# A one-core decoder layer: heads of a pair scored one after the other instead of interleaved

### Which function is being tuned?

```python
h = modulate(x, norm1_g, shift1, scale1)
q, k, v, qi, ki, wi, u_pool, g_attn, g_pool = split_cols(h @ w_in, IN_SIZES)
q, k = rms_norm(q, q_norm_g), rms_norm(k, k_norm_g)          # 8 heads of 64
# indexer: 4 heads of 64, one key vector; the 128 best causal keys of each query
iscore = sum_h relu(qi_h @ ki.T) * wi_h
sel = top_k(where(causal, iscore, -inf), 128)
# attention over the selected keys, with a penalty for distance
s = q_h @ k_h.T / 8 - slope_h * distance      # -inf where not selected
attn_h = softmax(s) @ v_h
merged = sigmoid(g_attn) * (attn @ w_attn_br) + sigmoid(g_pool) * (pool(u_pool) @ w_pool_br)
x = x + gate1 * (merged @ w_out)
x = x + gate2 * conv_ffn(modulate(x, norm2_g, shift2, scale2), w_up, conv_w, conv_b, w_down)
```

### What was edited?

`step_of` takes the steps head by head, the odd head of a pair first (1, 0, 3, 2, ...), all four blocks of a head in a row. The scores of a step are three matmuls in the step's own slot, in bank SC[t % 2], and wait for the reading of the step two before. The indexer's dots are issued one step at a time, behind each half of the high part and each half of the low part of a product. The products with V of an odd head use the 128 columns of both heads as weights, and the even head's, which come second, write the upper 64 partitions of the bank again; the two heads of a pair so share a bank, with the odd head's result on partitions 64 to 127. A finished pair is drained once, 128x512, instead of twice 64x512.

```diff
 def step_of(t):
-    pair, r = divmod(t, 2 * NT)
-    return 2 * pair + r % 2, ORDER[r // 2]
+    return t // NT ^ 1, ORDER[t % NT]
...
             for t in range(SLOTS):
-                if finished(t) is not None:
-                    m, e = finished(t)
-                    act.wait_ge(pv_ok, t - 3)
-                    me.did(act.activation(qT[e * HD:(e + 1) * HD, 0, m, :], HEADS[e][0:HD, :], ACT.Copy), head_hi)
+                if t >= 11 and t % (2 * NT) == 3:
+
+                    m = t // (2 * NT) - 1
+                    act.wait_ge(pv_ok, 2 * NT * (m + 1))
+                    me.did(act.activation(qT[:, 0, m, :], HEADS[m % 2][:, :], ACT.Copy), pair_hi)
...
-            def index_dots(n):
-
+            def index_dot(n):
                 i, h = n // IH + 1, n % IH
                 if n == 0:
                     await_drained(pe, ("kw", 0))
-                else:
-                    pe.wait_ge(i_relu, n)
+                if n >= 2:
+                    pe.wait_ge(i_relu, n - 1)
+                r = slice((h % 2) * HD, (h % 2 + 1) * HD)
                 for a, b in THREE:
-                    for e in range(2):
-                        r = slice(e * HD, (e + 1) * HD)
-                        mm = pe.matmul(SC[e][:, 0:(i + 1) * P], qiT[r, a, h // 2, i * P:(i + 1) * P],
-                                       kiT[r, b, 0:(i + 1) * P], start=(a, b) == (0, 0), stop=a == 1)
-                        if a == 1:
-                            mm.then_inc(i_dot, 1)
+                    mm = pe.matmul(SC[n % 2][:, 0:(i + 1) * P], qiT[r, a, h // 2, i * P:(i + 1) * P],
+                                   kiT[r, b, 0:(i + 1) * P], start=(a, b) == (0, 0), stop=a == 1)
+                mm.then_inc(i_dot, 1)
...
-                    high_products(sch.unit["q", n], bank(("q", n)), hT)
-                    index_dots(index_steps(n)[0])
-                    low_products(sch.unit["q", n], bank(("q", n)), hT)
-                    index_dots(index_steps(n)[2])
+                    halves_of(high_products, ("q", n), index_steps(n)[:2])
+                    halves_of(low_products, ("q", n), index_steps(n)[2:])
...
-                if t < STEPS and t % 2 == 0:
-
+                if t < STEPS:
                     h, i = step_of(t)
+                    r = slice((h % 2) * HD, (h % 2 + 1) * HD)
...
-                        pe.wait_ge(logit_ok, t)
+                        pe.wait_ge(logit_ok, t - 1)
                     for a, b in THREE:
-                        for e in range(2):
-                            r = slice(e * HD, (e + 1) * HD)
-                            mm = pe.matmul(SC[e][:, 0:(i + 1) * P], qT[r, a, h // 2, i * P:(i + 1) * P],
-                                           kT[r, b, h // 2, 0:(i + 1) * P], start=(a, b) == (0, 0), stop=a == 1)
-                            if a == 1:
-                                mm.then_inc(score, 1)
+                        mm = pe.matmul(SC[t % 2][:, 0:(i + 1) * P], qT[r, a, h // 2, i * P:(i + 1) * P],
+                                       kT[r, b, h // 2, 0:(i + 1) * P], start=(a, b) == (0, 0), stop=a == 1)
+                    mm.then_inc(score, 1)
...
                     for j in range(i + 1):
                         for a, b in THREE:
-                            mm = pe.matmul(HEADS[h % 2][0:HD, i * P:(i + 1) * P], vS[:, j, a, h, :],
+                            v = vS[:, j, a, 2 * pair:2 * pair + 2, :].rearrange("p h d -> p (h d)")
+                            mm = pe.matmul(HEADS[pair % 2][0:m, i * P:(i + 1) * P], v[:, 0:m],
                                            pT[:, (t - 1) % 2, b, j * P:(j + 1) * P],
                                            start=j == 0 and (a, b) == (0, 0), stop=j == i and a == 1)
```

More of the change, by code:

```diff
@@ L22 @@
 KF = FF // P
+NPAIR = H // 2
 WINDOWS = (2, 4, 8, 16)
@@ L71, in step_of @@
 def step_of(t):
-    pair, r = divmod(t, 2 * NT)
-    return 2 * pair + r % 2, ORDER[r // 2]
-def finished(t):
-    pair, e = divmod(t - 2 * NT - 2, 2 * NT)
-    return (pair, e) if pair >= 0 and e < 2 else None
+    return t // NT ^ 1, ORDER[t % NT]
 def filler(t):
@@ L402, in build_layer @@
         pv_ok = sem("pv_ok")
-        head_hi = sem("head_hi")
-        head_lo = sem("head_lo")
+        pair_hi = sem("pair_hi")
+        pair_lo = sem("pair_lo")
         m_ok = sem("m_ok")
@@ L1270, in _ @@
                     low_of(pT[:, t % 2, 1, 0:n], PT[t % 2][:, 0:n], pT[:, t % 2, 0, 0:n], pt_lo)
-                if finished(t) is not None:
-                    m, e = finished(t)
-                    r = slice(e * HD, (e + 1) * HD)
-                    dve.wait_ge(head_hi, 2 * m + e + 1)
-                    low_of(qT[r, 1, m, :], HEADS[e][0:HD, :], qT[r, 0, m, :], head_lo)
+                if t >= 11 and t % (2 * NT) == 3:
+                    m = t // (2 * NT) - 1
+                    dve.wait_ge(pair_hi, m + 1)
+                    low_of(qT[:, 1, m, :], HEADS[m % 2][:, :], qT[:, 0, m, :], pair_lo)
                 if t and filler(t - 1)[1] == "low" and filler(t - 1)[0][0] == "pb":
@@ L1521, in squares, with halves_of @@
                 mm.then_inc(sq_used, 1)
+            def halves_of(products, name, steps):
+                for n in range(2):
+                    products(sch.unit[name], bank(name), hT, ks=range(n * KD // 2, (n + 1) * KD // 2))
+                    index_dot(steps[n])
             for n in range(KA):
@@ L1583, in _ @@
             for t in range(SLOTS):
-                if t < STEPS and t % 2 == 0:
+                if t < STEPS:
                     h, i = step_of(t)
+                    r = slice((h % 2) * HD, (h % 2 + 1) * HD)
                     if t % (2 * NT) == 0:
                         pe.wait_ge(k_lo, h // 2 + 1)
-                    if t == 0:
-                        pe.wait_ge(kn_ok, 2)
+                    if t < 2:
+                        pe.wait_ge(kn_ok, t + 1)
                     else:
-                        pe.wait_ge(logit_ok, t)
+                        pe.wait_ge(logit_ok, t - 1)
                     for a, b in THREE:
-                        for e in range(2):
-                            r = slice(e * HD, (e + 1) * HD)
-                            mm = pe.matmul(SC[e][:, 0:(i + 1) * P], qT[r, a, h // 2, i * P:(i + 1) * P],
-                                           kT[r, b, h // 2, 0:(i + 1) * P], start=(a, b) == (0, 0), stop=a == 1)
-                            if a == 1:
-                                mm.then_inc(score, 1)
+                        mm = pe.matmul(SC[t % 2][:, 0:(i + 1) * P], qT[r, a, h // 2, i * P:(i + 1) * P],
+                                       kT[r, b, h // 2, 0:(i + 1) * P], start=(a, b) == (0, 0), stop=a == 1)
+                    mm.then_inc(score, 1)
                 if 2 <= t < STEPS + 2:
@@ L1619, in _ @@
                     pe.wait_ge(pt_lo, t - 2)
[L1622 to L1626, removed]
+                    pair, m = h // 2, P if h % 2 else HD
+                    if (t - 3) % (2 * NT) == 0:
+                        if pair == 1:
+                            who, n = drained_count[max(k for k in range(sch.chunk[FILLERS[0]]) if sch.bank[k] == 2)]
+                            pe.wait_ge(drained[who], n)
+                        if pair > 1:
+                            pe.wait_ge(pair_lo, pair - 1)
                     for j in range(i + 1):
                         for a, b in THREE:
-                            mm = pe.matmul(HEADS[h % 2][0:HD, i * P:(i + 1) * P], vS[:, j, a, h, :],
+                            v = vS[:, j, a, 2 * pair:2 * pair + 2, :].rearrange("p h d -> p (h d)")
+                            mm = pe.matmul(HEADS[pair % 2][0:m, i * P:(i + 1) * P], v[:, 0:m],
                                            pT[:, (t - 1) % 2, b, j * P:(j + 1) * P],
@@ L1633, in _ @@
             mod_columns(2)
-            pe.wait_ge(head_lo, H)
+            pe.wait_ge(pair_lo, NPAIR)
             for m in range(0, KD, 2):
```

### What does the profiler show before the change?

One profiled execution on the slowest core, in us unless ns is written; L12 is line 12 of the kernel. 1 busy time (PEld: TensorE's weight loads), 2 busy tenths in 40 slices (PEclk: granted clock), 3 DMA queues, 4 the chain that ended last, 5 costly groups with the idle time before them and its releaser, 6 DMA issues.

```text
span 778.5 us, 9535 instructions
## 1 busy us (share of the span) xinstructions
PE 746.8 (96%) x3618; PEld 603.0 (77%) x3618; DVE 375.8 (48%) x682; ACT 308.2 (40%) x496; POOL 354.1 (45%) x187
## 2 busy tenths in 40 slices
PE   4889999999989999989999999999999999999998
PEld 2367788787768788868877888888888888888886
DVE  2572599954656873558537435555443433000000
ACT  4244432446666753332326343444343443122121
POOL 1135268437556573454642444434343444444250
PEclk9979999999999999999999999999999999999999
DMA  8933113131053343546555432333233321232301
GB/s 325 366 111 109 55 56 107 55 109 54 2 165 105 109 163 108 195 138 206 165 178 187 122 106 72 94 109 109 63 100 109 108 94 60 91 108 95 123 27 55
DMA packets 94461, 91.72 MB, mean 118 GB/s; under 512 B 2003, under 2 KB 85711, under 8 KB 94415
## 3 DMA queue, kind: packets, MB, share of 16 engines
q1 hardware_dynamic: 92239, 82.71, 33.5%
q10 hardware_dynamic: 2176, 8.39, 3.2%
HBM read 89.00 MB, written 2.10 MB: 117 GB/s over the span
## 4 chain that ended last, share of the span: by engine, by line
PE 81%; DVE 10%; issue 3%; DMA 2%; ACT 2%; SPq 2%; ACTq 0%; DVEq 0%
PE bank L1374 48%; PE bank L1383 24%; DVE work L1158 2%; DVE top L1155 2%; PE bank L1405 2%; DMA ada<-in_w_ada_dram 2%; PE bank L1464 1%; DVE prob L1265 1%; PE bank L1410 1%; SPq L514 1%; PE bank L1629 1%; PE bank L1608 1%; DVE logit L1254 1%; PE bank L1519 1%; PE bank L1596 1%
## 5 line engine op out<-in xcount | busy, mean ns | idle before, releaser
L589 POOL TENSOR_TENSOR wsplit<-stage,wsplit 128x1024 fp32r<-128x1024 f32 (+2 forms) x127 | 288.5, 2276 | 368.6 <-ACT wsplit L700 368.5
L1374 PE MATMUL bank<-hT,wsplit 128*128 128x512 f32 x1200 | 286.9, 391 | 0.0
L1374 PEld LDWEIGHTS bank<-hT,wsplit 128*128 128x128 f32 x1200 | 223.9, 188 | 46.2
L700 ACT ACTIVATE wsplit<-stage 128x1024 fp32r<-128x1024 f32 (+2 forms) x127 | 125.5, 991 | 310.7 <-PE bank L1383 295.0
L1383 PE MATMUL bank<-hT,wsplit 128*128 128x512 f32 x600 | 150.0, 392 | 0.0
L1383 PEld LDWEIGHTS bank<-hT,wsplit 128*128 128x128 f32 x600 | 111.6, 188 | 23.8 <-issue 0.6
L1374 PE MATMUL bank<-guT,wsplit 128*128 128x512 f32 x352 | 84.0, 390 | 0.0
L1374 PEld LDWEIGHTS bank<-guT,wsplit 128*128 128x128 f32 x352 | 65.8, 188 | 13.5
L1336 DVE SCALAR_TENSOR_TENSOR yb<-bank,conv,yb 128x511 f32<-128x511 f32 (+1 forms) x44 | 33.0, 749 | 65.6 <-ACT yb L969 64.8
L1336 DVE SCALAR_TENSOR_TENSOR ya<-bank,conv,ya 128x511 f32<-128x511 f32 (+1 forms) x44 | 33.0, 750 | 60.4 <-ACT ya L969 59.6
L1361 DVE SCALAR_TENSOR_TENSOR xT<-bank,mod,xT 128x512 f32<-128x512 f32 x8 | 6.0, 751 | 111.5 <-PE bank L1383 111.5
(11 more groups left out here) (182 smaller groups left out, 806.8 us busy)
## 6 DMA issues: line engine op xcount, KB each, us to landing
stage<-in_w_up_dram SPq DMA_DIRECT2D x44, 512.0 KB, 5.0
stage<-in_w_in_dram SPq DMA_DIRECT2D x17, 1024.0 KB, 5.0
ada_mid<-in_w_ada_dram ACTq DMA_DIRECT2D x8, 1024.0 KB, 5.4
stage<-in_w_down_dram SPq DMA_DIRECT2D x8, 1024.0 KB, 5.3
ada<-in_w_ada_dram SPq DMA_DIRECT2D x7, 1024.0 KB, 12.5
stage<-in_w_ada_dram SPq DMA_DIRECT2D x4, 1024.0 KB, 5.4
stage<-in_w_out_dram SPq DMA_DIRECT2D x4, 1024.0 KB, 7.1
ada_last<-in_w_ada_dram SPq DMA_DIRECT2D x4, 1024.0 KB, 8.4
```

What stands on the lines that cost most here:

```text
L589: pool.tensor_tensor(unit_split(n, 1), unit_source(n), unit_split(n, 0).bitcast(F32), ALU.subtract).then_inc(low, 1)
L700: me.did(act.activation(unit_split(n, 0), unit_source(n), ACT.Copy), high)
L1374: pe.matmul(out_bank[:, :], hi[:, k, :], rhs[:, part, k0 + k, :], start=first and k == 0 and part == 0, stop=False)
```

### What were the times without the change?

| | |
|---|---|
| median of 3 runs | 781.17 us (780.26 to 781.64) |
| the profiled execution | 780.26 us |
| its span in the trace | 778.5 us |
| PE busy in the span | 746.8 us (96%) |
| the indexer's stretch, 66.80 to 91.90 us | 25.10 us |
| the attention loop, 180.53 to 301.74 us | 121.21 us, of it PE busy 115.09 |

### What was predicted before the run?

The prediction took TensorE (PE), busy 96% of the span, as the bound. 12.5 + 5.6 + 6.0 - 4.1 = 20.0 us gave 800.3 from the profiled execution or 801.2 from the median; it took 800.7 us, range 792.8 to 806.5.

### Faster or slower?

New time over old: 1.0227, so slower.

The changed kernel took 799.01 us (median of 4 runs, 798.09 to 799.55) against 780.71 for the kernel before in the same session: ratio 1.0227, 95% interval [1.0206, 1.0248], 18.3 us slower. The forecast was 800.7 us and +20.0; the time lies in the range, and the direction and the mechanism are as forecast. Three terms were somewhat off and one side effect was missed, and all of these misses point the same way: the change cost less than forecast.

What follows compares the result with a forecast made beforehand.

Steps and rivals of the forecast that it cites:

- Part 1: Attention loop: scores one head at a time make 16 extra groups of three on PE, each with entry and exit, +12.5 us.
- Part 2: Indexer's stretch: single dots make 12 groups of three from 6 of six, +5.6 us, lower bound 3.0.
- Part 3: Attention times V: odd heads load 128-column weights instead of 64 in 120 matmuls, +6.0 us.
- 120 x 0.05: V products of odd heads: each of 120 matmuls costs 0.05 us more with 128-column weights, +6.0 us.
- The rival by which 128 columns load in no more time than 64: V products: fast load makes 128-column weights cost no more, 6.0 us fall away, 794.7 us; within a rival of chance 0.12.
- Part 4: Drains of the heads: fewer, larger copies on ACT and subtractions on DVE, off PE's path, only shortening ACT and DVE.
- Part 5: PE's waits in the attention loop: longer slots absorb idle, 2.0 of 6.1 us stay, -4.1 us; bounds -6.1 and +3.
- four short slots with 0.5 us each stay: Attention loop slots 7, 15, 23, 27: cover for DVE's chain is 0.5 us too little, so 2.0 us of idle stay.
- Rival B: Attention loop: PE's waits for DVE stay (804.8 us) or grow by 3 (807.8 us); chance 0.13.
- rival C: Added PE work is cheaper: groups cost bare matmuls (793.0), 128-column V loads are free (794.7), both 787.0 us; chance 0.12.
- Rival D: Scores and dots: row halves never overlapped, so parts 1 and 2 are nearly 0; 780.6 or 774.6 us; chance 0.04.

Runs made afterwards that it cites:

- the indexer's runs: Indexer dots issued singly in the kernel before: 785.15 us; dots in interleaved pairs again in the changed kernel: 792.89 us.

### Why was the prediction right, and where it missed?

The loop's 12.25 us can be followed through three of these kernels: 121.21, with single scores 129.22 (+8.0), with the new order 127.81 (-1.4), with 128-column weights 133.46 (+5.65).

**Part 1, scores: +12.5 forecast, 12.3 to 12.4 measured.** Single scores raise PE's busy time by 11.8 us in the old order of steps and by 126.57 - 115.09 = 11.5 in the new. The forecast looks 0.7 to 1.0 too high against that, but the busy count is what is off: it counts PE busy until the modelled end of a matmul and so takes in the beginning of each wait, and the kernel before has more waits. Added up over PE's timeline from start to start, with a group's usual length where PE waits behind it, PE's work in the loop is 114.0 us before, 126.5 with single scores in the old order and 126.3 in the new. The mechanism (a group of three takes what six took, 16 more of them, each with an entry) is in the rows to 0.01 us. One slip: the rows give 0.73 us for six of 384 columns, 199.85 - 199.12, not 0.72; it moves no sum by 0.1.

**Part 2, dots: +5.6 forecast, 5.59 measured.** Both halves of it hold too: 3.05 for the lost overlap (3.0 in the prediction's lower bound) and 2.54 for the groups (2.6). The forecast left out what came behind it, -0.69 us. Before, PE waited there for DVE at a transpose of V:

```profile
PE bank L1540 <- DVE vS L1116: 0.8, 1, 0.8
```

and now 0.2. DVE's rounds of the selection, which stand ahead of the part of V that PE waits for, began 96.02 - 91.88 = 4.1 us behind the last dots' stretch, and now begin 101.27 - 98.39 = 2.9 us behind it, since the last piece of work is one step's dots and no longer two's. The first rounds in the kernel before and in the changed one:

```profile
96.02 1.48 DVE L1155 MAX8 top<-iscore 128x8 f32<-128x256 f32 x3
```

```profile
101.27 1.48 DVE L1150 MAX8 top<-iscore 128x8 f32<-128x256 f32 x3
```

That the 0.7 us come with the indexer's part is shown by both its runs; that they come by DVE's earlier start is read from these rows and was not tested apart.

**Part 3, V products: +6.0 forecast, 5.3 to 5.4 measured** by busy time in two pairs of kernels, 5.5 to 5.7 from start to start. The step "120 x 0.05" is over by up to a tenth. Twelve cost 0.57 more, not 0.60, and three cost 288.02 - 287.65 = 0.37 us against 0.27, so 0.03 each. Both fit 0.05 for every matmul of a group but the first, 104 of the 120: 104 x 0.052 = 5.4 us. That the first one's load is covered by what runs ahead of it is my reading of this and was not tested.

```profile
287.65 0.44 PE L1625 MATMUL bank<-pT,vS 128*128 128x128 f32 x3
288.02 0.55 PE L1589 MATMUL bank<-kT,qT 64*128 64x128 f32 x3
```

The rival by which 128 columns load in no more time than 64, and this part is 0, is out: with nothing changed but the column count and the partitions that the drain reads, +4.0 us (ratio 1.0052 [1.0035, 1.0068]).

**Part 4, drains.** Nothing to see, as said: DVE has 4 and ACT 4 instructions less.

**Part 5, waits: -4.1 forecast, -4.6 measured** by the idle time in the stage tables (6.12 to 1.51 us), and -5.8 from start to start (7.2 to 1.4). This is the term that was off most. Its first half, 6.1 us of idle, came from the busy count, which leaves out 1.1 us of the nine waits. In its second half the step "four short slots with 0.5 us each stay" was wrong: of slots 7, 15, 23 and 27 one kept a wait of 1.4 us and the others none. The chain from DVE's reading of a score to the normalised probabilities, 2.65 us in the prediction, takes 3.35 in slot 15 and 2.20 in slot 27, where GpSimd works beside the multiply, 1.52 in slot 7, where GpSimd ends during it, and 1.26 in slot 23, where it stands still. In all nine rows of this loop in which the multiply took over 1.2 us GpSimd was at work; no run here changes GpSimd's work alone.

Rival B did not come, though one line looks like it: DVE does wait for the scores in most slots now (34.0 us in 20 waits, where it was 9.2 in 5), but that is DVE's slack and not PE's loss. Read as a cause, that line would have misled.

```profile
DVE logit L1249 <- PE bank L1589: 34.0, 20, 3.8
```

**Sum.** 11.5 + 5.4 of busy time in the loop, less 4.6, plus 5.6, less 0.7: 17.2 us, for which the timed runs gave 18.3 (from the ratio's interval, 16.1 to 19.4). By starts it is 12.3 + 5.7 - 5.8 in the loop, the same 12.2. The forecast of 20.0 was 2.8 over the sum of the stretches, and by starts the largest piece of that is the waits: 1.7 from them, 0.7 from the missed side effect, 0.3 from part 3 and 0.2 from part 1, each rounded.

**The range** was open at its lower end for rival C, cheaper PE work. Its first half (single groups cost only the bare matmuls) falls with the indexer's runs (0.42 us for each extra group beyond the lost overlap), its second with the 128-column run. Rival D is excluded by the dots on one half: without different halves six matmuls of 512 columns take 1.58 us.

### What carries over to other kernels?

Matmuls with 64 rows are half price only if work for the other 64 rows stands close behind; splitting such a pair to smooth a schedule costs a whole group again, here 0.5 to 0.9 us, plus 0.1 us of entry, and the smoother order was worth 1.4 us against 11.8. Read a group's price from the start of its neighbour, and test "do they overlap?" by putting both on the same half: that needs no change of schedule. When PE is the engine without slack, an added microsecond costs between half (while there are waits to fill) and all of itself, so the same edit has two prices. Add up waits from start to start before using them as a term: a busy count leaves out the first part of each.

### What was not expected of the hardware?

The two halves of the rows run side by side even when a half's three matmuls are issued in a block ahead of the other's: 0.74 us for six of 384 columns, 0.73 interleaved, and 781.2 against 779.9 us with an interval that holds 1. And a matmul's modelled end, 0.39 us behind its start at a pitch of 0.23 for 512 columns, hides the beginning of a wait from the busy count, 0.06 to 0.24 us in the nine waits of the loop before. PE's timeline of the kernel before in slot 14 shows it:

```profile
226.51 0.44 PE L1608 MATMUL bank<-ident,prob 128*128 128x128 f32 x2
228.01 2.11 PE L1374 MATMUL bank<-mix,wsplit 128*128 128x512 f32 x8 [1.07 <-ACT ypool L826]
```

The bracket says 1.07 us. The two starts are 1.50 apart, and two such transposes take 0.19 where nothing waits: 1.31 us.
